# Another order for the engines' lists in a chunked RWKV-7 step, and tanh + 1 on GpSimd

## The chip, the cores and the metric

One Trainium2 chip, all 8 cores of it, one program on each. The metric is the device time of the slowest core in microseconds. Engines are named as in the profile: PE (TensorE), ACT (ScalarE), DVE (VectorE), POOL (GpSimd), SP (SyncE).

## What is computed

Two layers of a bidirectional trunk. The first holds a gated convolution and RWKV-7 time mixing, the second gated linear attention. The change touches only the RWKV-7 part, 16 heads of width 64, in two directions z over time:

```python
def step(s, inp):
    r_t, w_t, k_t, kk_t, a_t, v_t = inp
    s_kk = einsum('zbhvk,zbhk->zbhv', s, kk_t)
    s = s * w_t[..., None, :] - s_kk[..., :, None] * (kk_t * a_t)[..., None, :] + v_t[..., :, None] * k_t[..., None, :]
    return s, einsum('zbhvk,zbhk->zbhv', s, r_t)
```

Here `w` is the decay, exp(-exp(-softplus(-w_raw) - 0.5)), which is exp(-0.6065 sigmoid(w_raw)), `a` is a sigmoid, and both come from small low-rank products (lora). A sigmoid is had as (tanh(x/2) + 1)/2; the halves are folded into later constants, so that tanh + 1 (`sig`) is what stands in the code. The outputs of both directions are added, normalised and gated.

## The kernel before

Each core holds 2048 tokens. The RWKV part runs over four chunks `c` of four heads (stages w0 to w3). A chunk begins with projections and the end of the chunk before; then come five gate units on their own, and then 34 steps, i = -2 to 31. A step works on one block of 64 tokens per direction, for four (direction, pair of heads) units at once, 128 partitions holding two heads. The recurrence inside a block is solved in matrix form: the inverse of a unit triangular 64x64 matrix is built as a product of six factors, by repeated squaring.

Four things are under way in step i (`LEAD` is 7):

- Block i itself. `z0` (state and values into the block), ACT's copy of it, `uu` (the inverse times `z0`), ACT's copy, `ss` (new state sums) and `oo` (outputs); DVE's `dd` and `sb` make the next state, POOL's `xs` the decayed old one. The output is copied by ACT (`ob`, i below 16) or, from i = 16 on, added by DVE.
- Block a = i + 1, the later half of its inverse. A level k squares the power: PE's `lv`, copied by ACT's `pp`. A sum k multiplies it into the product: PE's `lt`, added by DVE's `tk`. Before, `pe_level` (line 675) issues both; levels 2 to 4 and sums 2 to 5 of block a lie in step i.
- Block b = i + 2. Its scores `scb` and `sck` share one PSUM bank (SCX) and are masked by DVE; `n0` is the first power, `bkt` the transposed operands, copied by ACT. Levels 0 and 1 and sum 1 follow in the same step; the start value of the product is POOL's `tk0` (tick 'tk' of POOL).
- Gate unit n = i + 7. PE's `lora`, ACT's two tanh (`th`, `ta`) and affine step `gg`, DVE's `sig`, scan `cs`, `t1b`, `bo` and `pr`, ACT's exponentials `en` and `ep`, POOL's `km`, `ff` (and `wle` for one direction), `ko`, `ao`, `ro`, and the bonus: eight small matmuls (`bon`) with DVE's copy or sum. `lora` and the bonus share the bank PJ.

What sets the order is written out by hand: each engine has one list per step (`pe_step` line 749, `act_step` 917, `dve_step` 1138, `pool_step` 1298), and executes it strictly in that order. Waits on semaphores stand in front of the operations; `claim` (line 295) makes PE wait until a PSUM bank has been read. Banks of the levels (IA) and sums (IT) alternate between even and odd blocks, and `bkt` and the levels of one block use the same IA bank; `n0` and the sums share IT. Gate buffers (TH, TA, GG, CSU, KM, T1B, EN) are single, so each unit's writer waits for the reader of the unit before. `pool_wk` (568) and `pool_w2` issue the weight loads of the next chunk from POOL's queue, between steps. SP stores the final states after POOL's `out`, once in four steps.

Of the kernel before, what the change touches and what calls it, by code (L numbers as in the profile page):

```python
# [118 lines left out]
def program(nc, ticks):  # L119
# [555 lines left out]
    def pe_level(pe, c, g, k):  # L675

        s = g % 2
        ia, it = IA[s], IT[s]
        if k == 0:
            pe.wait_ge('dve', 'n0', c, g)  # L680
            pe.wait_ge('dve', 'scb', c, g)
            claim(pe, ia, ('act', 'pp', c, g, 0))
            for u in range(4):
                for o in range(2):
                    for h in range(2):
                        nt, nn = SCB[g % 3][hs(h), u, 0:64], N0[s][hs(h), u, :]
                        m = mm(pe, PS[ia][hs(h), u * 128 + o * 64:u * 128 + (o + 1) * 64], nn if o else nt, nt if o else nn, True, True)
            m.then_inc(*pe.tick('lv', c, g, 0))
            return
# [2 lines left out]
        if k < 5:
            claim(pe, ia, ('act', 'pp', c, g, k))
            for u in range(4):
                for o in range(1 if k == 4 else 2):
                    for h in range(2):
                        a, at = pk[hs(h), u, 0:64], pk[hs(h), u, 64:128]
                        m = mm(pe, PS[ia][hs(h), u * 128 + o * 64:u * 128 + (o + 1) * 64], a if o else at, at if o else a, True, True)
            m.then_inc(*pe.tick('lv', c, g, k))
# [1442 lines left out]
```

## Time and profile before

| | us |
|---|---|
| median of 3 runs | 2370.26 (2368.85 to 2444.13) |
| the profiled execution | 2364.04 |
| its span, slowest core (4) | 2362.5 |
| spans of the 8 cores | 2354.1 to 2362.5 |
| mean granted clock of the cores | 0.831 to 0.845 |

A line in the trace can be that of a helper: L273 is every matmul, L277 every plain copy by ACT, L287 every tensor_tensor, L290 every scalar_tensor_tensor; the operation is then known by its tiles, shape and place in the list.

### The profile page before, as it was taken

Reading aid. Unit: us, or ns where it says so; the run is one execution under the profiler, and the core shown is the slowest. Engines: PE = TensorE matmul, PEld = TensorE weight load, DVE = VectorE, ACT = ScalarE, POOL = GpSimd, SP = SyncE. Lnnn points to the kernel's source line nnn. Section 1 sums busy time; section 2 is a strip of 40 time slices with the busy share of each in tenths; the row PEclk is TensorE's granted clock in tenths of the full one; section 3 lists DMA queues with packets and bytes.
Section 4 is the critical chain, followed back from the end, with each engine's and each line's share of the span. In section 5 each row is a group of like instructions: output and inputs, shape, how many; then the busy total and the mean of one; then the engine's idle time right before and its main releaser. Section 6 shows DMA issues by size and latency. Waiting matters only on the chain.

```text
span 2362.5 us, 88013 instructions; the slowest of 8 cores (2354.1 to 2362.5 us)
## 1 busy us (share of the span) xinstructions
PE 1766.0 (75%) x35222; PEld 1182.9 (50%) x35304; DVE 1487.0 (63%) x3023; ACT 1210.9 (51%) x2492; POOL 1028.4 (44%) x1395
## 2 busy tenths in 40 slices
PE   1599999767777857777776777785777759798656
PEld 0244444456665536667445666653666634244332
DVE  1577543377776657777646787665777775465446
ACT  2432210566664446766535776544776623464443
POOL 0433321365663346664336666244666431145320
PEclk9999999877777967777885787796878769898878
DMA  9355436011000002000000100000000063310502
GB/s 262 106 129 134 95 73 158 2 19 19 8 9 12 5 2 33 18 9 9 8 5 16 31 9 8 13 5 2 10 13 9 9 165 114 65 37 27 125 10 89
DMA packets 40834, 110.61 MB, mean 47 GB/s; under 512 B 4304, under 2 KB 10960, under 8 KB 37232
## 3 DMA queue, kind: packets, MB, share of 16 engines
q1 hardware_dynamic: 28288, 73.90, 9.8%
q0 software_dynamic: 12144, 31.07, 8.2%
q8 instruction: 286, 4.69, 0.8%
q14 instruction: 116, 0.95, 0.1%
HBM read 110.85 MB, written 25.17 MB: 58 GB/s over the span
## 4 chain that ended last, share of the span: by engine, by line
PE 54%; issue 13%; DVE 13%; ACT 12%; POOL 4%; DMA 2%; DVEq 0%; ACTq 0%; SPq 0%; POOLq 0%
PE ps L273 54%; ACT E L277 5%; DVE E L287 4%; POOL E L287 3%; DVE E L290 3%; DMA E<-ada 2%; DVE G L287 1%; DVE T L1589 1%; DVE E L284 1%; POOL G L287 1%; POOL T L287 1%; DVE HT L281 1%; ACT E L895 1%; ACT E L906 0%; DVE RSG L1723 0%
## 5 line engine op out<-in xcount | busy, mean ns | idle before, releaser
L273 PE MATMUL ps<-E 64*64 64x64 bf16 (+1 forms) x22592 | 747.1, 218 | 212.2 <-ACT E L277 116.3
L273 PEld LDWEIGHTS ps<-E 64*64 64x64 bf16 x22592 | 655.2, 128 | 301.2 <-issue 293.5
L277 ACT ACTIVATE E<-ps 128x512 bf16<-128x512 f32 (+2 forms) x1088 | 535.3, 520 | 420.1 <-PE ps L273 407.2
L287 POOL TENSOR_TENSOR E<-G,E 128x256 f32<-128x256 bf16 (+2 forms) x276 | 235.1, 852 | 392.0 <-ACT E L895 312.4
L287 DVE TENSOR_TENSOR E<-ps,E 128x256 bf16<-128x256 f32 (+1 forms) x704 | 303.3, 443 | 141.7 <-PE ps L273 131.4
L273 PE MATMUL ps<-G,E 64*64 64x64 bf16 (+1 forms) x3544 | 296.9, 230 | 40.0 <-DVE BON L1105 18.2
L287 DVE TENSOR_TENSOR E<-ps,CB 128x512 bf16<-128x512 f32 (+1 forms) x400 | 228.7, 598 | 113.4 <-PE ps L273 112.8
L273 PE MATMUL ps<-HT,E 128*128 128x512 bf16 x1189 | 269.2, 384 | 32.8 <-ACT E L277 12.5
L273 PEld LDWEIGHTS ps<-G,E 64*64 64x64 bf16 (+1 forms) x3544 | 204.9, 126 | 68.2 <-issue 56.2
L273 PE MATMUL ps<-HT,G 128*128 128x512 bf16 x803 | 202.3, 399 | 10.8 <-ACT E L867 5.1
L273 PEld LDWEIGHTS ps<-HT,E 128*128 128x128 bf16 x1216 | 119.1, 99 | 177.7 <-issue 42.5
L273 PEld LDWEIGHTS ps<-HT,G 128*128 128x128 bf16 x832 | 81.8, 102 | 121.7 <-issue 46.1
L273 PE MATMUL ps<-IDB,E 64*64 64x64 bf16 (+1 forms) x2656 | 91.6, 209 | 66.0 <-DVE E L287 52.7
L287 POOL TENSOR_TENSOR E<-E,FT 128x256 f32<-128x256 f32 x128 | 108.3, 846 | 72.9 <-DVE E L287 65.7
L290 DVE SCALAR_TENSOR_TENSOR E<-E 128x256 bf16<-128x256 f32 x128 | 55.2, 431 | 133.8 <-ACT E L907 132.5
L287 POOL TENSOR_TENSOR FT<-E,MSK 128x4 f32<-128x4 f32 x128 | 54.5, 426 | 157.9 <-ACT E L907 157.3
L273 PE MATMUL ps<-ONEB,E 64*64 64x1 bf16 x1024 | 43.9, 182 | 101.0 <-DVE E L290 100.7
L273 PEld LDWEIGHTS ps<-IDB,E 64*64 64x64 bf16 (+1 forms) x2656 | 73.1, 123 | 90.4 <-issue 88.8
L273 PE MATMUL ps<-OB,E 128*128 128x512 bf16 x501 | 110.6, 379 | 1.5 <-DVE G L290 0.9
L287 POOL TENSOR_TENSOR E<-E,ID 128x256 bf16<-128x256 bf16 x128 | 85.2, 666 | 58.9 <-DVE E L287 56.6
L277 ACT ACTIVATE G<-ps 128x512 bf16<-128x512 f32 (+1 forms) x138 | 68.4, 499 | 74.7 <-PE ps L273 73.8
L1058 DVE TENSOR_TENSOR_SCAN E<-CB,E 128x256 f32<-128x256 bf16 x128 | 95.4, 745 | 13.2
(176 smaller groups left out, 2731.2 us busy)
## 6 DMA issues: line engine op xcount, KB each, us to landing
E<-ada SPq DMA_DIRECT2D x48, 512.0 KB, 5.9
x<-G SPq DMA_DIRECT2D x48, 256.0 KB, 2.1
G<-xT SPq DMA_DIRECT2D x8, 1024.0 KB, 21.7
E<-ewt POOLq DMA_DIRECT2D x32, 256.0 KB, 9.6
G<-ewt POOLq DMA_DIRECT2D x32, 256.0 KB, 4.0
G<-x SPq DMA_DIRECT2D x8, 1024.0 KB, 9.9
E<-ewout POOLq DMA_DIRECT2D x2, 2048.0 KB, 18.1
o_wkv<-E SPq DMA_DIRECT2D x32, 128.0 KB, 1.8
```

Source lines behind the costliest of these rows:

```text
L273: return pe.h.matmul(out, lhsT, rhs, start=start, stop=stop)
L277: return act.h.activation(out=out, in_=in_, func=ACT.Copy)
L281: return e.h.tensor_scalar(out=out, in0=a, scalar1=s1, scalar2=s2, op0=op0, op1=op1)
L284: return e.h.tensor_scalar(out=out, in0=a, scalar1=s1, scalar2=None, op0=op0)
L287: return e.h.tensor_tensor(out=out, in0=a, in1=b, op=op)
L290: return e.h.scalar_tensor_tensor(out=out, in0=a, scalar=s, in1=b, op0=op0, op1=op1)
L895: act.h.activation(out=GG, in_=TA, func=ACT.Identity, bias=HW[:, 40 + jj:41 + jj], scale=HW[:, 32 + jj:33 + jj]).then_inc(*act.tick('gg', ...
L1058: dve.h.tensor_tensor_scan(out=CSU, data0=CB[:, B_RS:B_RS + 256], data1=TH, initial=0.0, op0=ALU.mult, op1=ALU.add).then_inc(*dve.tick('cs ...
L1589: dve.h.tensor_tensor_scan(out=Ta[:], data0=CB[:, B_RST:B_RST + 512], data1=Tb[:], initial=0.0, op0=ALU.mult, op1=ALU.add).then_inc(*dve.t ...
```

## The change

Every engine gets a new list for the step; some helpers are split so that their parts can be placed apart (`pe_level` into `pe_lv` and `pe_lt`; `n0` and `oo` out of `pe_sck` and `pe_so`; the two tanh, the two exponentials; `pr` out of `dve_b2`; POOL's four operand products).

- PE's list now begins with sum 2 of block a, and `scb` (of block i + 3), `z0` (of i + 1), the bonus of unit n, sum 5 of block a and level 2 of block b stand at its end. `bkt` stands ahead of `sck`, `oo` behind level 4.
- DVE adds sum 5 and the output of the block before in the next step (third and fifth in its list), which is why it has a step 32. `pr` stands ahead of `bo`.
- tanh + 1 (`sig`) goes from DVE to POOL, first in its list; then `xs` (for this block, not the next), `tk0`, `out` (one step later), `km`, `ro`, `ko`, `ao`, `ff`.
- ACT has `z0` of the next block and `ob` at the end, the second exponential behind the copy of level 4.
- Waits that follow from this: PE's `scb` waits for `ao` in place of `ro`; `en` waits for `ff` or `wle` in place of `ro`; the scan waits for POOL's `sig`.
- Four gate units stand ahead of the steps instead of five, and the steps run from -3.

`ok(j)` is 0 <= j < 32. The diff, cut to the lists and the changed waits:

```diff
...
     def pe_scb(pe, c, g):
         pe.wait_ge('dve', 'bo', c, 4 * (g // 4) + 3)
-        pe.wait_ge('pool', 'ro', c, 4 * (g // 4) + 3)
+        pe.wait_ge('pool', 'ao', c, 4 * (g // 4) + 3)
...
+    ok = lambda j: 0 <= j < 32
+
     def pe_step(pe, c, i):
         a, b, n = i + 1, i + 2, i + LEAD
-        A, B, C, N = a >= 0 and a < 32, b < 32, i >= 0, n < 32
-        pe_z0(pe, c, i) if C else None
-        pe_scb(pe, c, b) if B else None
-        pe_bonus(pe, c, n - 1) if n <= 32 else None
-        pe_level(pe, c, a, 2) if A else None
-        pe_u(pe, c, i) if C else None
-        pe_lora(pe, c, n) if N else None
-        pe_sck(pe, c, b) if B else None
-        pe_level(pe, c, a, 3) if A else None
-        pe_so(pe, c, i) if C else None
-        pe_bkt(pe, c, b) if B else None
-        pe_level(pe, c, a, 4) if A else None
-        pe_level(pe, c, b, 0) if B else None
-        pe_level(pe, c, a, 5) if A else None
-        pe_level(pe, c, b, 1) if B else None
+        pe_lt(pe, c, a, 2) if ok(a) else None
+        pe_lora(pe, c, n) if ok(n) else None
+        pe_bkt(pe, c, b) if ok(b) else None
+        pe_sck(pe, c, b) if ok(b) else None
+        pe_u(pe, c, i) if ok(i) else None
+        pe_n0(pe, c, b) if ok(b) else None
+        pe_lt(pe, c, a, 3) if ok(a) else None
+        pe_lv(pe, c, a, 3) if ok(a) else None
+        pe_so(pe, c, i) if ok(i) else None
+        pe_lv(pe, c, b, 0) if ok(b) else None
+        pe_lt(pe, c, a, 4) if ok(a) else None
+        pe_lv(pe, c, a, 4) if ok(a) else None
+        pe_oo(pe, c, i) if ok(i) else None
+        pe_lv(pe, c, b, 1) if ok(b) else None
+        pe_lt(pe, c, b, 1) if ok(b) else None
+        pe_scb(pe, c, b + 1) if ok(b + 1) else None
+        pe_z0(pe, c, i + 1) if ok(i + 1) else None
+        pe_bonus(pe, c, n) if ok(n) else None
+        pe_lt(pe, c, a, 5) if ok(a) else None
+        pe_lv(pe, c, b, 2) if ok(b) else None
...
-            for n in range(1, LEAD - 2):
+            for n in range(1, LEAD - 3):
                 pe_lora(pe, c, n)
                 pe_bonus(pe, c, n - 1)
-            for i in range(-2, 32):
+            pe_bonus(pe, c, LEAD - 4)
+            for i in range(-3, 32):
                 pe_step(pe, c, i)
...
-    def act_exps(act, c, n):
+    def act_en(act, c, n):
         act.wait_ge('dve', 'cs', c, n)
         if n or c:
             prev = (c, n - 1) if n else (c - 1, 31)
             act.wait_ge('dve', 'bo', *prev)
-            act.wait_ge('pool', 'ro', *prev)
+            act.wait_ge('pool', 'wle' if UZ[prev[1] % 4][0] == 0 else 'ff', *prev)
         else:
             act.wait_ge('pool', 'en0')
         cs = CSU.rearrange("p (q t) -> p q t", t=64)
         act.h.activation(out=EN[0][:, :, 1:65], in_=cs, func=ACT.Exp, scale=-HLAM).then_inc(*act.tick('en', c, n))
+
+    def act_ep(act, c, n):
+        cs = CSU.rearrange("p (q t) -> p q t", t=64)
         act.h.activation(out=EN[1][:, :, 1:65], in_=cs, func=ACT.Exp, scale=HLAM).then_inc(*act.tick('ep', c, n))
 
...
         a, b, n = i + 1, i + 2, i + LEAD
...
-        act_gate(act, c, n) if N else None
-        act_pp(act, c, a, 3) if A else None
-        act_gg(act, c, n) if N else None
...
-        act_pp(act, c, b, 0) if B else None
-        act_exps(act, c, n) if N else None
-        act_pp(act, c, b, 1) if B else None
+        act_pp(act, c, a, 2) if ok(a) else None
+        act_th(act, c, n) if ok(n) else None
+        act_bkt(act, c, b) if ok(b) else None
+        act_uu(act, c, i) if ok(i) else None
+        act_ta(act, c, n) if ok(n) else None
+        act_pp(act, c, a, 3) if ok(a) else None
+        act_gg(act, c, n) if ok(n) else None
+        act_pp(act, c, b, 0) if ok(b) else None
+        act_en(act, c, n) if ok(n) else None
+        act_pp(act, c, a, 4) if ok(a) else None
+        act_ep(act, c, n) if ok(n) else None
+        act_pp(act, c, b, 1) if ok(b) else None
+        act_z0(act, c, i + 1) if ok(i + 1) else None
+        act_ob(act, c, i) if 0 <= i < 16 else None
...
-    def dve_cum(dve, c, n):
-        dve.wait_ge('act', 'th', c, n)
-        ts1(dve, TH, TH, 1.0, ALU.add).then_inc(*dve.tick('sig', c, n))
-        dve.wait_ge('dve', 'sig', c, n)
+    def dve_scan(dve, c, n):
+        dve.wait_ge('pool', 'sig', c, n)
...
     def dve_step(dve, c, i):
         a, b, n = i + 1, i + 2, i + LEAD
...
-        dve_bon(dve, c, n - 1) if n <= 32 else None
-        dve_tk(dve, c, a, 2) if A else None
...
-        dve_tk(dve, c, a, 3) if A else None
-        dve_cum(dve, c, n) if N else None
-        if C:
...
-            dve_sb(dve, c, i + 1) if i < 31 else None
-        dve_tk(dve, c, a, 4) if A else None
-        dve_b1(dve, c, n) if N else None
-        if C and i >= 16:
-            dve.wait_ge('pe', 'oo', c, i)
-            dve.wait_ge('act', 'ob', c, 31 - i)
-            o = Oa[:, 31 - i:i + 1:2 * i - 31]
-            tt(dve, o, o, PS[CH1][:, 0:256].rearrange("p (k a v) -> p k a v", k=2, a=2), ALU.add).then_inc(*dve.tick('ob', c, i))
-        dve_b2(dve, c, n) if N else None
-        dve_tk(dve, c, a, 5) if A else None
-        dve_tk(dve, c, b, 1) if B else None
+        dve_bon(dve, c, n - 1) if LEAD - 3 < n <= 32 else None
+        dve_scb(dve, c, b) if ok(b) else None
+        dve_tk(dve, c, i, 5) if ok(i) else None
+        dve_tk(dve, c, a, 2) if ok(a) else None
+        dve_ob(dve, c, i - 1) if 17 <= i < 33 else None
+        dve_sck(dve, c, b) if ok(b) else None
+        dve_n0(dve, c, b) if ok(b) else None
+        dve_tk(dve, c, a, 3) if ok(a) else None
+        dve_scan(dve, c, n) if ok(n) else None
+        dve_dd(dve, c, i) if ok(i) else None
+        dve_b1(dve, c, n) if ok(n) else None
+        dve_sb(dve, c, i + 1) if 0 <= i < 31 else None
+        dve_tk(dve, c, a, 4) if ok(a) else None
+        dve_pr(dve, c, n) if ok(n) else None
+        dve_b2(dve, c, n) if ok(n) else None
+        dve_tk(dve, c, b, 1) if ok(b) else None
...
-            for n in range(LEAD - 2):
-                dve_cum(dve, c, n)
+            for n in range(LEAD - 3):
+                dve_scan(dve, c, n)
                 dve_bon(dve, c, n - 1) if n else None
                 dve_b1(dve, c, n)
                 dve_b2(dve, c, n)
+                dve_pr(dve, c, n)
+            dve_bon(dve, c, LEAD - 4)
             dve_sb(dve, c, 0)
-            for i in range(-2, 32):
+            for i in range(-3, 33):
                 dve_step(dve, c, i)
...
+
+    def pool_sig(pool, c, n):
+        pool.wait_ge('act', 'th', c, n)
+        ts1(pool, TH, TH, 1.0, ALU.add).then_inc(*pool.tick('sig', c, n))
...
     def pool_step(pool, c, i):
-        a, b, n = i + 1, i + 2, i + LEAD
...
-        pool_km(pool, c, n) if N else None
-        pool_xs(pool, c, i + 1) if C and i < 31 else None
-        pool_out(pool, c, i) if C and i % 4 == 3 else None
-        pool_opnd(pool, c, n) if N else None
+        b, n = i + 2, i + LEAD
+        pool_sig(pool, c, n) if ok(n) else None
+        pool_xs(pool, c, i) if 1 <= i < 32 else None
+        pool_tk0(pool, c, b) if ok(b) else None
+        pool_out(pool, c, i - 1) if 0 < i < 32 and i % 4 == 0 else None
+        pool_km(pool, c, n) if ok(n) else None
+        pool_ro(pool, c, n) if ok(n) else None
+        pool_ko(pool, c, n) if ok(n) else None
+        pool_ao(pool, c, n) if ok(n) else None
+        pool_ff(pool, c, n) if ok(n) else None
+        pool_out(pool, c, 31) if i == 31 else None
...
-            for n in range(LEAD - 2):
+            for n in range(LEAD - 3):
+                pool_sig(pool, c, n)
                 pool_km(pool, c, n)
-                pool_opnd(pool, c, n)
+                pool_ro(pool, c, n)
+                pool_ko(pool, c, n)
+                pool_ao(pool, c, n)
+                pool_ff(pool, c, n)
             pool_xs(pool, c, 0)
-            for i in range(-2, 32):
+            for i in range(-3, 32):
...
```

## Rows read from the trace of the kernel before

**Rows 1.** the page, part 1: busy time, share of the span, instructions

```profile
PE 1766.0 (75%) x35222; PEld 1182.9 (50%) x35304; DVE 1487.0 (63%) x3023; ACT 1210.9 (51%) x2492; POOL 1028.4 (44%) x1395
```

**Rows 2.** windows over 30 steps of each chunk, with their sum

```profile
core 4: us, PE busy (x) PEld busy (x) DVE busy (x) ACT busy (x) POOL busy (x), PEclk, DMA share, GB/s
...
886.03:1137.27 251.24, 194.00 (x6662) 169.68 (x6663) 183.89 (x460) 165.88 (x376) 141.98 (x220) 0.74 0.09 17
...
sum 993.36, PE 756.10 PEld 658.42 DVE 734.09 ACT 663.56 POOL 564.39; mean PE 189.03 PEld 164.61 DVE 183.52 ACT 165.89 POOL 141.10
```

**Rows 3.** windows over one step at each clock level, scan to scan

```profile
560.70:567.98 7.28, 4.53 (x195) 3.77 (x192) 6.31 (x17) 5.80 (x14) 5.85 (x9) 1.00 0.06 20
1332.10:1342.70 10.60, 8.32 (x240) 7.35 (x239) 6.31 (x16) 6.32 (x15) 6.08 (x11) 0.50 0.23 42
```

**Rows 4.** timeline of DVE in the full-clock step; start, us, operation, [idle before]

```profile
561.81 0.43 DVE L287 TENSOR_TENSOR E<-E,FT 128x256 bf16<-128x256 f32 x1
...
562.48 0.50 DVE L290 SCALAR_TENSOR_TENSOR E<-E,G 128x256 f32<-128x256 f32 x1
563.16 0.43 DVE L290 SCALAR_TENSOR_TENSOR E<-E 128x256 bf16<-128x256 f32 x1 [0.17 <-ACT E L907]
563.50 0.51 DVE L290 SCALAR_TENSOR_TENSOR E<-E,VEC,OB 128x256 bf16<-128x256 f32 x1
563.93 0.74 DVE L287 TENSOR_TENSOR E<-ps,E 128x256 bf16<-128x256 f32 x2
...
566.32 1.02 DVE L287 TENSOR_TENSOR E<-ps,CB 128x512 bf16<-128x512 f32 x2 [0.59 <-PE ps L273]
...
567.59 0.28 DVE L284 TENSOR_SCALAR E<-E 128x256 f32<-128x256 f32 x1
567.98 0.69 DVE L1058 TENSOR_TENSOR_SCAN E<-CB,E 128x256 f32<-128x256 bf16 x1
```

**Rows 5.** timeline of PE in the same step, its longest waits

```profile
561.28 0.44 PE L273 MATMUL ps<-E 64*64 64x64 bf16 x16 [0.42 <-ACT E L277]
562.71 0.72 PE L273 MATMUL ps<-E 64*64 64x64 bf16 x34 [0.99 <-DVE E L287]
...
564.16 0.29 PE L273 MATMUL ps<-ONEB,E 64*64 64x1 bf16 x8 [0.27 <-DVE E L290]
...
565.49 0.38 PE L273 MATMUL ps<-G,E 128*128 128x256 bf16 x2 [0.21 <-DVE BON L1105]
```

**Rows 6.** timeline of POOL in the same step

```profile
560.70 1.15 POOL L287 TENSOR_TENSOR E<-G,E 128x256 f32<-128x256 bf16 x1 [2.11 <-ACT E L895]
...
564.02 0.68 POOL L287 TENSOR_TENSOR E<-E 128x256 bf16<-128x256 f32 x1
```

**Rows 7.** timeline of ACT in the same step

```profile
561.82 0.60 ACT L277 ACTIVATE E<-ps 128x512 bf16<-128x512 f32 x1
...
565.97 0.47 ACT L882 ACTIVATE E<-ps,HW 128x256 f32<-128x256 f32 x1 [0.21 <-PE ps L273]
```

**Rows 8.** groups of POOL in the second chunk's steps; count, busy us, mean ns

```profile
L576 POOL DMA_DIRECT2D G<-ewt x8 | 4.7, 593 | 0.0
...
L1296 POOL COPY E<-E 128x128 f32<-128x128 f32 x7 | 2.3, 323 | 0.0
```

**Rows 9.** timelines of POOL and of DVE after the last chunk

```profile
1930.34 1.90 POOL L287 TENSOR_TENSOR E<-G,BON 128x1024 f32<-128x1024 bf16 x1 [1.23 <-DVE E L287]
1934.43 2.69 POOL L287 TENSOR_TENSOR G<-G,GST 128x1024 f32<-128x1024 f32 x1 [2.19 <-DVE G L287]
1937.10 1.20 POOL L284 TENSOR_SCALAR NGB<-VEC 128x8 f32<-128x8 f32 x1
...
1935.47 2.73 DVE L287 TENSOR_TENSOR E<-G,E 128x1024 bf16<-128x1024 f32 x1
...
1939.44 1.23 DVE L287 TENSOR_TENSOR E<-G,E 128x1024 bf16<-128x1024 f32 x1
```

**Rows 10.** windows over four start-up units of the second chunk

```profile
839.90:863.09 23.19, 3.49 (x40) 1.68 (x38) 11.67 (x24) 10.11 (x22) 13.77 (x21) 0.54 0.00 1
```

More of the change, by code:

```diff
@@ L681, in pe_level, with pe_lt @@
             pe.wait_ge('dve', 'scb', c, g)
[L682 to L689, printed above, removed]
+        else:
+            pe.wait_ge('act', 'pp', c, g, k - 1)
+        pk = PP[s][(k - 1) % 2]
+        claim(pe, ia, ('act', 'pp', c, g, k))
+        for u in range(4):
+            for o in range(1 if k == 4 else 2):
+                for h in range(2):
+                    if k == 0:
+                        at, a = SCB[g % 3][hs(h), u, 0:64], N0[s][hs(h), u, :]
+                    else:
+                        a, at = pk[hs(h), u, 0:64], pk[hs(h), u, 64:128]
+                    m = mm(pe, PS[ia][hs(h), u * 128 + o * 64:u * 128 + (o + 1) * 64], a if o else at, at if o else a, True, True)
+        m.then_inc(*pe.tick('lv', c, g, k))
+    def pe_lt(pe, c, g, k):
+        s = g % 2
+        it = IT[s]
         pk = PP[s][(k - 1) % 2]
         pe.wait_ge('act', 'pp', c, g, k - 1)
[L692 to L699, printed above, removed]
         pe.wait_ge('pool', 'tk', c, g) if k == 1 else pe.wait_ge('dve', 'tk', c, g, k - 1)
@@ L915, in act_pp, with act_z0, act_uu, act_bkt @@
             acopy(act, PP[g % 2][k % 2][:, :, 0:64], ia[:, :, 0:64]).then_inc(*act.tick('pp', c, g, k))
+    def act_z0(act, c, i):
+        act.wait_ge('pe', 'z0', c, i)
+        acopy(act, Z0, u4(PS[CH0][:, 0:256], 64)).then_inc(*act.tick('z0', c, i))
+    def act_uu(act, c, i):
+        act.wait_ge('pe', 'uu', c, i)
+        acopy(act, UU, u4(PS[CH0][:, 256:512], 64)).then_inc(*act.tick('uu', c, i))
+    def act_bkt(act, c, b):
+        act.wait_ge('pe', 'bkt', c, b)
+        if b < 3 and c:
+            act.wait_ge('dve', 'wy', c - 1, 7)
+        acopy(act, BKT[b % 3], PS[IA[b % 2]][:].rearrange("p (u o t) -> p u o t", u=4, o=2)).then_inc(*act.tick('bkt', c, b))
@@ L970, in act_wkv @@
             act_end(act, c - 1) if c else None
-            act_gate(act, c, 0)
+            act_th(act, c, 0)
+            act_ta(act, c, 0)
             act_gg(act, c, 0)
-            for n in range(1, LEAD - 2):
-                act_gate(act, c, n)
+            for n in range(1, LEAD - 3):
+                act_th(act, c, n)
+                act_ta(act, c, n)
                 act_gg(act, c, n)
-                act_exps(act, c, n - 1)
-            act_exps(act, c, LEAD - 3)
-            for i in range(-2, 32):
+                act_en(act, c, n - 1)
+                act_ep(act, c, n - 1)
+            act_en(act, c, LEAD - 4)
+            act_ep(act, c, LEAD - 4)
+            for i in range(-3, 32):
                 act_step(act, c, i)
@@ L1136, in z4, with dve_scb, dve_sck @@
         return ap.rearrange("p (z a) t -> p z a t", z=2)
+    def dve_scb(dve, c, b):
+        dve.wait_ge('pe', 'scb', c, b)
+        if b >= 3:
+            dve.wait_ge('pe', 'oo', c, b - 3)
+        elif c:
+            dve.wait_ge('dve', 'wy', c - 1, 7)
+        tt(dve, z4(SCB[b % 3]), z4(u4(PS[SCX][:], 128)), mkB(), ALU.mult).then_inc(*dve.tick('scb', c, b))
+    def dve_sck(dve, c, b):
+        dve.wait_ge('pe', 'sck', c, b)
+        tt(dve, z4(SCK[b % 3]), z4(u4(PS[SCX][:], 128)), mkB(), ALU.mult).then_inc(*dve.tick('sck', c, b))
@@ new lines, in dve_n0, with dve_dd @@
+    def dve_n0(dve, c, b):
+        dve.wait_ge('pe', 'n0', c, b)
+        tt(dve, z4(N0[b % 2]), z4(u4(PS[IT[b % 2]][:, 0:256], 64)), mkN(), ALU.mult).then_inc(*dve.tick('n0', c, b))
+    def dve_dd(dve, c, i):
+        dve.wait_ge('pe', 'ss', c, i)
+        dve.wait_ge('pool', 'xs', c, i)
+        if i % 4 == 1 and i > 4:
+            dve.wait_ge('pool', 'out', c, i // 4 - 1)
+        elif i == 1 and c:
+            dve.wait_ge('pool', 'out', c - 1, 7)
+        tt(dve, DS[i % 2], XS[i % 2], PS[CH0][:, 0:256], ALU.add).then_inc(*dve.tick('dd', c, i))
```

99 lines of the change are left out of this document (44 added, 55 removed).

## The prediction

> **What bounds the kernel now.** I read the page first. No engine is full: PE is busy 75% of the span, DVE 63%, ACT 51%, POOL 44% [rows 1]. That is the picture of engines handing work round. Next the windows, because the change is confined to the recurrent steps. From the `sb` of one step to the next, 30 times in each of the four chunks, 120 steps take 993.36 us, 8.28 us each. Per step DVE is busy 734.09/120 = 6.12 us, ACT 5.53, POOL 4.70, PE 6.30, at a granted clock near 0.78 [rows 2]. Single steps show two populations: one at the full clock takes 7.28 us with PE busy 4.53, one wholly at the lower of the two levels (1.2 GHz) takes 10.60 us with PE busy 8.32; DVE is busy 6.31 in both [rows 3]. So at the full clock the floor of a step is the DVE list, and 7.28 - 6.31 = 0.97 us are DVE's gaps; at the lower level PE is the longest list.
>
> Then the timelines of that 7.28 us step, to see what makes the gaps. DVE stands still 0.17 us for the second exponential, and 0.59 us for matmuls (the `sck` scores) [rows 4]. PE stands still longest four times: 0.42 us before level 0 (ACT must first empty the bank of `bkt`, issued two matmul groups earlier), 0.99 before the last sum of the older block (DVE's sum 4), 0.27 before the bonus (DVE's `pr`), 0.21 before lora (DVE's copy of the bonus, which sits behind sum 5, sum 1 and `scb`) [rows 5]. Each time a producer has been issued just ahead of its consumer on the in-order PE. POOL idles 2.11 us until ACT's `gg` comes [rows 6].
>
> **The change part by part.** Nothing is removed; some 20 PE groups, 14 ACT, 16 DVE and 7 POOL operations per step are put in another order, and one 128x256 fp32 tensor_scalar moves from DVE to POOL. I walk a full-clock step of the new lists, with each operation's duration as in [rows 4 to 7]: DVE sums 0.42 (0.33 start to start, as two take 0.74), masks 0.69, scan 0.69, ACT copies of 512 columns 0.60, tanh 0.47. The links come from the same timelines: about 0.3 us from a group's last matmul to its copy, 0.15 from an ACT or DVE end to PE.
>
> Zero is the first matmul of sum 2. PE goes on with lora, `bkt` and `sck`; `sck` needs only DVE's `scb`, now second in its list, so it starts at 0.7 and DVE can mask it at 1.3 almost without a gap (the 0.59 falls to about 0.15). `uu` waits for sum 5, which now comes third on DVE (0.9), and starts at 1.0. Level 3 waits for sum 2 and starts at 1.5; state sums `ss` wait for ACT's copy of `uu` and start at 2.1; level 0 at 2.5 finds its bank long empty, as `bkt` was moved before it; sum 4 starts at 3.0; level 1 waits for its copy and starts at 4.0; the bonus waits for `pr` at 5.2; then sum 5 and level 2, and the next sum 2 at 5.9, 0.15 after DVE's sum 1. On ACT: copy 2 at 0.1, tanh 0.75 to 1.2, copy 3 at 2.3, `gg` done 3.4, `en` 3.8, `ep` done 4.8. On POOL: tanh + 1 from 1.4 to 1.9, `xs`, `tk0`, `km` 3.6 to 4.5, then `ro`, `ko`, `ao`, `ff` until 7.2, which is 1.3 in the next step, just when the next tanh arrives. On DVE scan starts at 2.6, `pr` ends at 5.1, `bo` and sum 1 end at 5.8. The lists close at 5.9 us, DVE with hardly a gap. The PE stalls of 0.42 and 0.99 are gone; the waits for `pr` and sum 1 stay.
>
> The walk leaves collisions out, so I size the step by the DVE list: busy 6.31, less 0.28 for the moved operation [rows 4], plus 0.17 for the added output (one sum of 0.33, in half of the steps; this one had none), plus gaps of 0.30 in place of 0.97: 6.50 us at the full clock.
>
> *The moved operation.* No tensor_scalar of this size runs on POOL before. From below, a copy of 128x128 takes 0.32 [rows 8], from above the 128x8 tensor_scalar took 1.20 us [rows 9], and with 256 columns it might be 1.9. I take 0.5, near the copy, as the 1.20 has another cause (next). At 1.9 the scan would start 1.3 us later, 0.7 of it beyond what waits in front of it: 7.2 us a step.
>
> *What POOL's fuller list meets.* In the stretch after the last chunk [rows 9] DVE's 128x1024 sum with both inputs in SBUF takes 2.73 us beside a POOL operation and 1.23 alone; POOL's of 1.90 takes 2.69 beside DVE; and the 128x8 one ends 0.10 us after the DVE operation that covers it. The two engines take turns, yet only for the part in which data move: the POOL operation that lost was longer by 0.79 us although DVE's ran 0.94 us beside it, 0.15 us being free. `km` shows it within a step, 1.15 us over the scan [rows 6]. DVE's operations of this kind are scan, `t1b`, `bo`, `pr` and `sb`, 0.69 + 0.50 + 0.43 + 0.51 + 0.43 = 2.5 us a step [rows 4]. Today POOL idles for over a third of the time and they mostly miss; in the new lists both engines are nearly full. Some of that is inside the 6.31 already; my 0.30 of gaps is all the further price I allow.
>
> The Trainium skill's "SBUF — State Buffer", section "SBUF: two separate sides", says that DVE and GpSimd share a port pair as an exclusive lock, held for the whole instruction, which the loser waits out. The two pairs agree that they exclude each other [rows 9]; they disagree on the whole of the instruction, by those 0.15 us. Strictly by the page nothing would overlap, the 7.95 us under the first rival below, and the whole would come to 2344.
>
> *The clock.* With 6.50 at full clock and, by the 10.60 us step less its shortened stalls, some 9.0 at the lower level (PE busy 8.32 and 0.7 of waits), the mean depends on the share of time f at the lower level. Before it is 0.44 (clock 0.78), and 1/(0.56/7.3 + 0.44/10.6) = 8.5 against 8.28 measured, so the reckoning is fair. The low level goes with sparse matmuls: a start-up stretch with PE busy 3.49 of 23.19 us shows 0.54 [rows 10]. The new step holds the same matmuls in less time without the sparse tail of stalls; I take 0.92, f = 0.15: 1/(0.85/6.50 + 0.15/9.0) = 6.79 us. (f = 0 and f = 0.44 give 6.5 and 7.4.)
>
> *Start of each chunk.* One of five units ahead of the steps becomes a light step. The units took 23.19/4 = 5.8 us [rows 10]. Their scan followed the previous `ep` by `bo`, `pr` and tanh + 1 (0.43 + 0.51 + 0.28 = 1.2 us [rows 4]); now tanh + 1 stands behind POOL's `ro`, `ko`, `ao`, `ff` of that unit (four by some 0.65, `ko` being 0.68 [rows 6], 2.6 us) and takes 0.5 itself, with the links some 3.4. Four units by 3.4 - 1.2 = 2.2 is +8.8 us, less some 3.8 as the first steps shorten with the rest: +5 a chunk, +20 in all. Nothing covers this. Between -5 (if the next tanh was the later one anyway) and +35.
>
> *DMA.* POOL's 10 weight loads a chunk stay at their steps, issued after the step's list, 0.59 us each [rows 8]; they hid in POOL's idle time, and uncovered cost at most 40 x 0.59 = 24 us. I take none: `sig` has 0.7 us of slack, and the chunk that needs them comes hundreds of microseconds later. The stores of `out` move a step later, with SP idle.
>
> *Sum.* The profiled execution took 2364.04 us (span 2362.5), 0.3% under the median 2370.26, so I keep its scale. 2364 - 120 x (8.28 - 6.79) + 20 = 2364 - 179 + 20 = 2205; I say 2200.
>
> **The rivals.**
> *POOL and DVE take turns through most of the step.* POOL's 5.85 us [rows 3], less the about 0.9 of waiting that `km`, `xs`, `out` and `ff` contain, are 4.95; with tanh + 1 at 0.5 and DVE's 2.5, 7.95 if nothing overlapped, 7.4 if each exclusion spares only part of the fixed cost. 2364 - 120 x 0.88 + 20 = 2280. For it: the stretched pairs [rows 9]. Against: POOL's fixed part demonstrably overlaps.
> *No difference.* The ring `pr`, bonus, sum 5, level 2, sum 2 stays, and `uu` now waits for sum 5, `en` for `ff`. If these eat the gaps, a step stays near 8.1: 2364 - 22 + 20 = 2360. Against: the stalls of 0.42 and 0.99 lose their cause.
> *The clock falls, and the kernel is slower.* The new order spreads the matmuls evenly, and the dense run between bonus and sum 4 is broken up. If that keeps PE at the lower level, every step is a PE step of 9.0 us: 2364 + 86 + 20 = 2470. It decides where f passes 0.77, a granted clock below 0.62 in the steps, where the mean passes 8.28. Against: matmuls per microsecond rise.
>
> **How the numbers follow.** Forecast 0.60; taking turns 0.20; no difference 0.12; clock 0.08. A measurement here can tell about 2% from no change. The first two are faster by more: 0.80 / 0.12 / 0.08. The range runs from 2100 (5.9 us a step, the bare walk) to 2340 (7.9), which takes in the costs at their upper ends and half of the no-difference case.
>
> **What would show it.** Right: `sb` to `sb` 6.5 to 7.1 us; DVE busy over 85% of a step; no PE stall before level 0 or sum 5; POOL's longest idle under 1 us; clock of the steps about 0.9; scans of the start-up 7 to 8 us apart. Wrong: POOL busy over 95% with operations stretched beyond 0.8 us (turns); PE still waiting 1 us in one place; a step clock below 0.7; tanh + 1 over 1 us.

## The result, and the profile after

The changed kernel takes 2291.8 us (median of 4 runs, 2289.15 to 2300.06) against 2371.06 for the kernel before on the same chip, a ratio of 0.9675, 95% interval 0.9642 to 0.9707. Ratios and intervals, here and below, leave out executions in which the cores of a die showed a lower granted clock and a longer time (one of the four of the kernel before, 2444.13 us). It is faster by 3.3%, about 78 us, where 170 had been forecast. The measured time lies inside the range of 2100 to 2340, but less than half of the gain came, and the profile shows that the reasons are not those of the forecast's sum.

First the page of the changed kernel, part 1 (busy time, share of the span, instructions), beside [rows 1]:

```profile
PE 1700.6 (74%) x35304; PEld 1120.3 (49%) x35304; DVE 1531.5 (67%) x2895; ACT 1196.7 (52%) x2492; POOL 1090.5 (48%) x1523
```

PE's share has hardly moved (75 to 74%), DVE's has risen from 63 to 67%. Then the windows over the 30 steps of each chunk, `sb` to `sb`, as in [rows 2]:

```profile
core 7: us, PE busy (x) PEld busy (x) DVE busy (x) ACT busy (x) POOL busy (x), PEclk, DMA share, GB/s
...
875.52:1101.93 226.41, 173.98 (x6655) 151.68 (x6657) 197.81 (x436) 161.11 (x377) 154.75 (x244) 0.88 0.10 19
...
sum 904.91, PE 686.67 PEld 599.09 DVE 784.60 ACT 646.88 POOL 613.50; mean PE 171.67 PEld 149.77 DVE 196.15 ACT 161.72 POOL 153.38
```

A step takes 904.91/120 = 7.54 us, against 8.28 before and 6.79 forecast: 120 x 0.75 = 90 us, the whole miss. The granted clock of the second chunk's steps rose from 0.74 to 0.88. DVE is busy 784.60/120 = 6.54 us a step where it was 6.12, although an operation of 0.29 us has left it. The groups of DVE in the second chunk's steps say what became longer (count, busy us, mean ns of one, idle time ahead of them). Before:

```profile
L290 DVE SCALAR_TENSOR_TENSOR E<-E 128x256 bf16<-128x256 f32 x25 | 10.7, 428 | 20.4 <-ACT E L907 20.1 <-DVE E L290 0.3
L284 DVE TENSOR_SCALAR E<-E 128x256 f32<-128x256 f32 x24 | 7.0, 293 | 0.0
```

After:

```profile
L290 DVE SCALAR_TENSOR_TENSOR E<-E 128x256 bf16<-128x256 f32 x25 | 21.3, 853 | 0.0
L1092 DVE TENSOR_TENSOR_SCAN E<-CB,E 128x256 f32<-128x256 bf16 x24 | 20.9, 873 | 0.0
L287 DVE TENSOR_TENSOR E<-E,FT 128x256 bf16<-128x256 f32 x31 | 19.9, 640 | 1.0 <-DVE E L287 0.5
```

`bo` (the first line of each fence) went from 428 to 853 ns, the scan from 691 to 873 and the state's product `sb` from 425 to 640. All have their inputs in SBUF and now run beside POOL; that this is the reason is tested below for `bo`. The moved tanh + 1, 293 ns on DVE, takes 850 on POOL:

```profile
L284 POOL TENSOR_SCALAR E<-E 128x256 f32<-128x256 f32 x24 | 20.4, 850 | 25.2 <-ACT E L896 21.2 <-DVE G L287 4.0
```

The Trainium skill's "GPSIMD Engine Reference", section "Engine selection", says that one-input elementwise work runs at roughly line rate there; this row, 2.9 times DVE's time for the same shape, disagrees.

The summed waits of PE over the same stretches (us in total, times, longest) name a second thing. Before:

```profile
PE ps L273 <- ACT E L277: 24.5, 52, 0.7
PE ps L273 <- issue: 14.1, 19, 1.9
```

After:

```profile
PE ps L273 <- issue: 29.0, 38, 1.8
...
PE ps L273 <- ACT E L277: 4.2, 18, 0.4
```

The waits for ACT's copies have gone from 24.5 to 4.2 us, as the new order promised. But "issue", time in which PE waited for nothing that the profile shows, doubled to 29.0 us, about 1 us a step. In the timeline such a stall stands in the middle of a group of matmuls that have no wait between them:

```profile
935.27 1.07 PE L273 MATMUL ps<-E 64*64 64x64 bf16 x36
...
937.80 0.21 PE L273 MATMUL ps<-G,E 64*64 64x64 bf16 x1 [1.46 <-issue]
937.81 0.27 PE L273 MATMUL ps<-E 64*64 64x64 bf16 x4
```

PE stops for 1.46 us in the middle of such a group. Counting PE's instructions in the trace from one such stall to the next gives 256, within two, or a multiple of it. The DMA queues of the stretch show a queue that carries instructions (packets, MB, share):

```profile
q8 instruction: 54, 0.88, 1.6%
```

54 pieces of 16 KB in 226.41 us, on average one per 4.19 us. In the same stretch the trace has 6655 matmuls, 6657 weight loads and 502 semaphore instructions of PE: 13814 instructions, which is 54 times 256, or 461 a step. So the pieces are PE's. The Trainium skill's "Runtime: NRT & Kernel Launch", section "Instruction fetch mechanics", has instruction memory refilled in blocks of 16 KiB, 256 instructions; this trace agrees. The page also calls the cost of crossing a block mostly hidden, and the runs below show where it is not.

### The profile page after: what moved, and what is told of

It reads as the page before. It is cut to its first block, busy times and chain, and to the rows that moved or that the text cites. A ratio compares the mean times of both kernels' runs of the same rounds, so it can differ in the third digit from the quotient of the medians.

```text
span 2291.9 us, 88507 instructions; the slowest of 8 cores (2278.6 to 2291.9 us)
## 1 busy us (share of the span) xinstructions
PE 1700.6 (74%) x35304; PEld 1120.3 (49%) x35304; DVE 1531.5 (67%) x2895; ACT 1196.7 (52%) x2492; POOL 1090.5 (48%) x1523
## 4 chain that ended last, share of the span: by engine, by line
PE 52%; issue 15%; DVE 13%; ACT 9%; POOL 7%; DMA 2%; DVEq 0%; SPq 0%; ACTq 0%; POOLq 0%
PE ps L273 52%; DVE E L287 4%; POOL E L287 4%; DVE E L290 3%; DMA E<-ada 2%; ACT E L277 2%; DVE G L287 1%; DVE T L1668 1%; POOL E L284 1%; POOL T L287 1%; POOL G L287 1%; DVE HT L281 1%; DVE E L1092 1%; ACT E L914 0%; ACT E L925 0%
## 5 line engine op out<-in xcount | busy, mean ns | idle before, releaser
L273 PE MATMUL ps<-E 64*64 64x64 bf16 (+1 forms) x22592 | 670.8, 207 | 190.3 <-issue 89.7
L277 ACT ACTIVATE E<-ps 128x512 bf16<-128x512 f32 (+2 forms) x1088 | 555.6, 522 | 320.0 <-PE ps L273 309.4
L273 PEld LDWEIGHTS ps<-E 64*64 64x64 bf16 x22592 | 591.1, 119 | 250.0 <-issue 232.4
L273 PEld LDWEIGHTS ps<-G,E 64*64 64x64 bf16 (+1 forms) x3544 | 191.4, 116 | 87.7 <-issue 77.5
L284 POOL TENSOR_SCALAR E<-E 128x256 f32<-128x256 f32 x128 | 108.6, 849 | 210.9 <-ACT E L896 172.9
L287 POOL TENSOR_TENSOR E<-OB,E 128x256 bf16<-128x256 bf16 x128 | 94.5, 738 | 114.4 <-ACT E L929 103.4
L273 PE MATMUL ps<-IDB,E 64*64 64x64 bf16 (+1 forms) x2656 | 90.6, 208 | 60.1 <-DVE E L287 51.6
L287 POOL TENSOR_TENSOR E<-E,ID 128x256 bf16<-128x256 bf16 x128 | 107.5, 840 | 46.0 <-DVE E L287 46.0
L290 DVE SCALAR_TENSOR_TENSOR E<-E 128x256 bf16<-128x256 f32 x128 | 97.4, 761 | 40.4 <-ACT E L929 39.9
L287 POOL TENSOR_TENSOR E<-E,FT 128x256 f32<-128x256 f32 x128 | 84.8, 663 | 66.2 <-DVE E L287 65.6
L896 ACT ACTIVATE E<-ps,HW 128x256 f32<-128x256 f32 x128 | 60.5, 473 | 106.1 <-PE ps L273 101.5
```

Of the source, the lines that this page charges most:

```text
L273: return pe.h.matmul(out, lhsT, rhs, start=start, stop=stop)
L277: return act.h.activation(out=out, in_=in_, func=ACT.Copy)
L284: return e.h.tensor_scalar(out=out, in0=a, scalar1=s1, scalar2=None, op0=op0)
L287: return e.h.tensor_tensor(out=out, in0=a, in1=b, op=op)
L290: return e.h.scalar_tensor_tensor(out=out, in0=a, scalar=s, in1=b, op0=op0, op1=op1)
```

## The experiments

Three theories were set against each other. **T**: DVE, stretched by POOL, holds the step. **P** (R2 in the first four expectations): PE's own list, its columns, waits and clock, holds it. **F**, formed only after the first four runs: PE's instructions arrive too slowly, and the step cannot be shorter than its number of pieces times some 4 us. A fourth, R1, that the 0.85 us of tanh + 1 on POOL hold the step, stands only in the first expectations.

All ratios are to the kernel before on the same chip, with 95% intervals. Steps are quoted from the slowest core, `sb` to `sb` over 30 steps of the second chunk. The eight cores of one execution differ in this number, from 7.48 to 7.64 us in the changed kernel, and the same kernel on another chip gave 7.64 for its slowest core where 7.55 stands here. So differences below some 0.15 us a step between two runs mean nothing.

**Where tanh + 1 stands.** Three edits of one operation. The changed kernel with it back on DVE (`pool_sig` is gone from POOL's lists):

```
 def dve_scan(dve, c, n):
-    dve.wait_ge('pool', 'sig', c, n)
+    dve.wait_ge('act', 'th', c, n)
+    ts1(dve, TH, TH, 1.0, ALU.add).then_inc(*dve.tick('sig', c, n))
+    dve.wait_ge('dve', 'sig', c, n)
```

> The kernel after, with tanh + 1 back on DVE in front of the scan; everything else in the new order. Theory T (DVE is the bound of a step, and POOL's reads of SBUF stretch DVE's two-input operations by about 1 us a step): DVE gets 0.28 us more to do and the scan has no POOL hop; a step goes from 7.5 to 7.6-7.8 us, the start of each chunk is 6 us shorter, total 2280-2310. Rival R1 (the 0.85 us that tanh + 1 takes on POOL, with its two links, is what holds the step at 7.5): a step falls to 7.1 or less, total below 2240. Rival R2 (PE's ring of waits or its clock holds the step): no change of the step, total 2265.

Measured: 2287.29 us, ratio 0.9605 [0.9586, 0.9623], step 7.70 us: in T's ranges, and R1 is out. The kernel before with only that operation moved to POOL, first in its list:

> The kernel before, with only tanh + 1 moved to POOL, first in its list. T: DVE has gaps there and gains nothing from 0.28 us less; the chain tanh, tanh + 1, scan, exponentials grows by 0.85 + 0.3 - 0.4 us, so a step gets 0.2 to 0.6 us longer and the start of each chunk 6 to 8 us longer: 2410-2470. R1: as T, nearer to 2470. R2: the steps unchanged, only the starts longer, 2395-2400.

Measured: 2415.67 us, ratio 1.0139 [1.0119, 1.0159], step 8.51 us. The total lies at T's lower edge; the step grew by 0.13 us (8.37 before; as the median of the cores over four chunks 8.27 to 8.39), less than T's 0.2. And the changed kernel with it on ACT (an Identity with a bias of 1):

> The kernel after, with tanh + 1 on ACT (Identity with a bias of one, behind the second tanh). T: the step loses only the collisions that tanh + 1 itself made and those of a POOL list that starts 0.85 us earlier; 7.3-7.5 us a step, the starts 5 us shorter, total 2245-2275. R1: a step at 7.1 or less, total below 2230. R2: 2265-2275, as only the starts change.

Measured: 2283.30 us, ratio 0.9583 [0.9559, 0.9607], step 7.71 us. All three missed here: T and P both had 2275 at most, and T a step of 7.3 to 7.5. The part of the change that moves the operation is a loss by itself, and the new order without it is at least as fast. In the changed kernel the loss sits in the start of each chunk. The timeline of DVE in the changed kernel's start has the scans at

```profile
824.83 0.69 DVE L1092 TENSOR_TENSOR_SCAN E<-CB,E 128x256 f32<-128x256 bf16 x1 [0.77 <-POOL E L284]
...
833.35 1.08 DVE L1092 TENSOR_TENSOR_SCAN E<-CB,E 128x256 f32<-128x256 bf16 x1 [2.35 <-POOL E L284]
...
841.23 1.09 DVE L1092 TENSOR_TENSOR_SCAN E<-CB,E 128x256 f32<-128x256 bf16 x1 [2.33 <-POOL E L284]
...
848.99 1.08 DVE L1092 TENSOR_TENSOR_SCAN E<-CB,E 128x256 f32<-128x256 bf16 x1 [2.21 <-POOL E L284]
```

some 7.8 us apart from the second on, each behind an idle time of 2.2 to 2.4 us that POOL's tanh + 1 ends; before they were 5.8 apart [rows 10]. In the steps of the changed kernel its place hardly matters.

**Without the products' collisions.** POOL's `ro`, `ko` and `ao` become memsets. This leaves out the three operand products; POOL's other operations stay.

```
-tt(pool, q4(op[:, 3, :]), q4(KM), ekb(z), ALU.mult)
+pool.h.memset(op[:, 3, :], 0.0)
```

> The kernel after, with POOL's three operand products ro, ko and ao left out and replaced by setting their tiles to zero (three memsets, which read nothing). T: DVE's bo falls back from 0.85 to 0.43 us and pr from 0.67 to 0.5, DVE busy from 7.0 to about 6.4 us a step, the step from 7.5 to 6.8-7.0, total 2210-2235. R1: tanh + 1 keeps its length and place, a step at 7.3-7.5, total 2265-2290. R2: no change, 2285-2295.

Measured in two runs: 2273.89 us, ratio 0.9549 [0.9526, 0.9572]. The window over the steps:

```profile
864.12:1089.55 225.43, 166.48 (x6642) 145.35 (x6638) 181.72 (x436) 159.05 (x375) 120.72 (x244) 0.92 0.10 19
```

DVE is busy 6.06 us a step in place of 6.59, and `bo` takes 413 ns again:

```profile
L290 DVE SCALAR_TENSOR_TENSOR E<-E 128x256 bf16<-128x256 f32 x25 | 10.3, 413 | 0.0
```

Not all collisions are gone: the scan still takes 807 ns and `sb` 637, the latter beside POOL's `km`. But 0.53 us a step of DVE's work has left, and yet the step is 7.51 us, where the changed kernel's is 7.55, against T's 6.8 to 7.0. Theory T, on its own, fell here. The total fell all the same, mostly in the starts of the chunks: first scan to first step takes 864.12 - 817.80 = 46.3 us here and 50.7 in the changed kernel. What the DVE list gave up came back as stalls of PE, whose "issue" waits grew from 29.0 to 42.3 us:

```profile
PE ps L273 <- issue: 42.3, 45, 2.3
```

That, and the 256 instructions between stalls, is where F comes from.

**Fewer instructions, the same columns.** Leaves out the transposed powers and the second transposed operand; the masks are scaled by 1/16.

```
-for o in range(2):
-    for h in range(2):
-        m = mm(pe, PS[ia][hs(h), u * 128 + o * 64:u * 128 + (o + 1) * 64], ...)
+for h in range(2):
+    m = mm(pe, PS[ia][hs(h), u * 128:(u + 1) * 128], ...)
```

> Base: the changed kernel, 7.54 us from state to state, 92% of TensorE's records before and after it 226 matmuls a step. Here levels 0 to 3 and the transposes of the operands issue one matmul of 128 columns in place of two of 64: the columns stay, 40 of 226 matmuls a step go, each with its weight load (about 80 of 468 instructions). Leaves out: the transposed powers and the second transposed operand are no longer what they should be; the masks are scaled by 1/16 to keep the numbers small. Theory F (TensorE's instructions come in pieces of 16 KB, 256 of them, one every 4.2 us in the steps, and TensorE runs dry between two): 388 instructions are 1.52 pieces, 6.3 us by the fetch alone, so VectorE (7.0 us busy per step with the collisions) is next and the step is 6.8 to 7.1 us; the total falls by 50 to 90 us. Rival P (the matmuls' columns, TensorE's waits and the clock hold the step): the columns and the waits are the same, the step stays 7.4 to 7.6 us. Rival T (VectorE with its collisions): stays 7.5.

Measured: 2255.22 us, ratio 0.9475 [0.9459, 0.9492].

```profile
865.08:1082.02 216.94, 169.73 (x5460) 141.94 (x5456) 197.20 (x436) 159.21 (x374) 155.62 (x244) 0.91 0.11 19
```

```profile
PE ps L274 <- issue: 16.8, 30, 1.9
```

The step is 216.94/30 = 7.23 us, 0.32 shorter than the changed kernel's, a little above F's 6.8 to 7.1, and the pieces come 44 to the stretch, on average every 4.93 us. P and T said no change. PE is busy 0.14 us a step less (5.80 to 5.66), and its "issue" waits, the larger part, fell by 0.41 (29.0 to 16.8 us over 30 steps); part of that came back as waits for DVE.

**More instructions, the same columns.** The mirror, with nothing left out:

```
-m = mm(pe, PS[SCX][hs(h), u * 128:(u + 1) * 128]..., opnd(u, g)(h, 2), opnd2(u, g, h), True, True)
+for o in range(2):
+    m = mm(pe, PS[SCX][hs(h), u * 128 + o * 64:...], opnd(u, g)(h, 2), opnd(u, g)(h, o), True, True)
```

> The mirror of it, nothing left out: the 16 score matmuls of 128 columns a step become 32 of 64 columns, 32 more instructions a step (468 to 500) at the same columns and waits. Theory F: 500/256 pieces at 4.1 to 4.2 us are 8.0 to 8.2 us, so the step grows by 0.4 to 0.6 us and the total by 50 to 75 us against the changed kernel (ratio to the kernel before about 0.99). Rivals P and T: 7.5 to 7.6 us a step, total within 15 us of the changed kernel's (ratio 0.97).

Measured: 2360.09 us, ratio 0.9896 [0.9873, 0.9920], against 0.9675 for the changed kernel: 2.2% of the time lost to 16 more matmuls a step. Over the four chunks the step is 7.99 us, at F's lower edge (7.98 to 8.03 on the eight cores); the changed kernel's is 7.54. The second chunk's window, its "issue" waits and its pieces:

```profile
923.32:1159.30 235.98, 173.31 (x7135) 152.70 (x7131) 194.45 (x436) 161.32 (x377) 152.85 (x245) 0.88 0.10 18
```

```profile
PE ps L273 <- issue: 44.4, 49, 1.8
```

```profile
q8 instruction: 57, 0.93, 1.7%
```

57 in 235.98 us, every 4.14 us: the interval has stayed, their number has grown. The split hardly made PE busier: 173.31 us here and 173.98 in the changed kernel; as the median of the cores 5.90 and 5.75 us a step. It lengthened the waits without a name, from 29.0 to 44.4 us, by more than the stretch grew (9.6 us).

**The same split in the kernel before.** The same edit of the score matmuls.

> The kernel before with its 16 score matmuls of 128 columns a step split into 32 of 64, as was done to the changed kernel (there +0.4 us a step and 0.022 of the total). Nothing left out. Theory F: the kernel before takes a piece of 256 instructions only every 4.65 us where 4.1 are possible, so it has room for 28 more instructions: 500/256 pieces at 4.1 us are 8.0 us, below its 8.28; the step grows by 0 to 0.3 us, ratio to before 1.00 to 1.013. Rival (a matmul and its weight load cost their time on TensorE wherever they stand, no fetch needed): +0.4 us a step as in the changed kernel, ratio 1.018 to 1.025.

Measured: 2396.54 us, ratio 1.0073 [1.0048, 1.0097], a third of what it cost in the changed kernel. It lies in F's range and below the rival's; the step went from 8.27 to 8.46 us (median of the cores, four chunks). In the kernel before a piece came every 251.24/54 = 4.65 us and PE mostly waited for other engines; with the split every 254.60/57 = 4.47. So the price of an instruction depends on the step around it. By itself this would not rule out that a matmul costs its time on PE, as waits for other engines could hide that too; the nearly unchanged busy time of the run above speaks against it.

**Fewer columns, the same instructions.** Leaves out half of the output's columns and the output's scores; masks scaled by 1/16.

```
-mm(pe, PS[CH1][hs(h), o:o + 64], opnd(u, i)(h, 1), SB[i % 2][hs(h), u, :], True, False)
+mm(pe, PS[CH1][hs(h), o:o + 32], opnd(u, i)(h, 1), SB[i % 2][hs(h), u, 0:32], True, False)
```

> The cross of it: the same number of matmuls and waits, but 1792 columns a step fewer (oo with 32 columns in place of 64, both score groups with 64 in place of 128), 0.75 us of TensorE at full clock. Leaves out: half of the output's columns and the output's scores, masks scaled by 1/16. Theory F: the step stays 7.4 to 7.6 us, TensorE's busy time falls and its stalls grow by as much. Rival P: the step falls by 0.5 to 0.75 us, to 6.8 to 7.0, total 60 to 90 us less. Rival T: 7.5.

Measured: 2315.60 us, ratio 0.9725 [0.9706, 0.9744].

```profile
880.53:1113.11 232.58, 184.25 (x6664) 160.95 (x6660) 201.12 (x436) 163.33 (x377) 150.81 (x245) 0.76 0.10 18
```

The step is 7.75 us, not shorter but 0.2 longer. P's 6.8 to 7.0 did not come, and F's 7.4 to 7.6 with less busy time of PE did not either. The cross is not a clean one: the granted clock fell from 0.88 to 0.76, so that PE was busy longer with fewer columns (184.25 us against 173.98). At one clock the columns might still have told; this run settles nothing between P and F, and the other runs speak for F.

**The stream alone.** At the end of its program PE runs 3584 matmuls with no wait, the operand rows alternating between the two halves of the array. Only the first part still has other work beside it, DVE's last operations and stores.

```
+for w, cnt in ((1, 1024), (64, 1024), (128, 1024), (256, 512)):
+    for r in range(cnt):
+        mm(pe, PS[GBK][hs(r % 2), 0:w], IDB[hs(r % 2), 0:64], BRHS[hs(r % 2), 0:w], True, True)
```

> TensorE alone after everything else of the changed kernel has ended, no waits, no other engine: 1024 matmuls of 1 column, 1024 of 64, 1024 of 128, 512 of 256, each with its weight load, all weights 64 rows. Theory F: with 1 and with 64 columns the same time per matmul, 256 instructions (128 matmuls) per 3.3 to 4.0 us, so about 28 us for 1024, with a gap of some tenths of a us at every 128th matmul; with 128 columns 1024 matmuls take 55 us and the gaps shrink or go, with 256 they are gone (512 matmuls 55 us). Rival: no gaps in any part, 1024 matmuls of 64 columns in their busy time, 24 to 28 us, and those of 1 column in much less.

Measured: 2415.30 us, a single run whose total counts for nothing. The windows over the four parts (columns as in the windows above):

```profile
2296.75:2326.14 29.39, 28.25 (x1023) 27.75 (x1025) 5.39 (x8) 0.58 (x1) 0.00 (x0) 0.50 0.22 76
2326.14:2354.56 28.42, 19.37 (x1032) 18.57 (x1029) 0.00 (x0) 0.00 (x0) 0.00 (x0) 0.92 0.02 5
2354.56:2385.36 30.80, 29.72 (x1036) 28.77 (x1031) 0.00 (x0) 0.00 (x0) 0.00 (x0) 1.00 0.02 4
2385.36:2413.25 27.89, 27.89 (x518) 27.89 (x513) 0.00 (x0) 0.00 (x0) 0.00 (x0) 1.00 0.01 2
```

With 1, 64 and 128 columns 1024 matmuls take 29.39, 28.42 and 30.80 us, so 128 of them, 256 instructions, take 3.7, 3.6 and 3.85 us. Only the part of 64 columns shows the supply as the limit. In the first part, at half the clock, and in the third PE is busy nearly all the time (28.25 and 29.72 us), so what sets their time is not told apart. In the part of 64 columns PE is busy only 19.37 us, and its timeline is a comb:

```profile
2338.37 2.21 PE L273 MATMUL ps<-G,IDB 64*64 64x64 bf16 x128 [1.53 <-issue]
2341.84 2.21 PE L273 MATMUL ps<-G,IDB 64*64 64x64 bf16 x128 [1.26 <-issue]
```

128 matmuls in 2.21 us, then 1.3 to 1.5 us of nothing, with no other engine at work. The queue has eight pieces in this part, as in the first and the third, and four in the last, one for each 128 matmuls with their weight loads:

```profile
q8 instruction: 8, 0.13, 2.0%
...
q8 instruction: 4, 0.07, 1.0%
```

With PE alone at work the queue can only be PE's. With 256 columns the stalls are gone, as 128 matmuls then take 7.0 us. F's figure for the first two parts was right, its gaps of some tenths too small. The expectation for the last two was wrong by nearly half: a matmul of 128 columns took 30 ns and not 53. That neighbours on the two halves overlap is the likely reason; no run used one half alone.

**Both taken away.** Fewer instructions and no products (what both leave out is named above).

> The run with 388 in place of 468 instructions a step (7.13 to 7.23 us from state to state, VectorE 7.05 us busy of 7.41) with GpSimd's three operand products replaced by memsets to zero as well. Leaves out: those products, the transposed powers, the second transposed operand; masks scaled by 1/16. With all of TensorE's instructions in place the same removal moved the step by less than 0.05 us. Theory F then T (with the fetch out of the way VectorE is what holds the step): VectorE's busy time falls to 6.4 to 6.5 and the step to 6.6 to 6.9 us. Rival (VectorE's share is high but the ring through TensorE and ScalarE holds the step here too): 7.1 to 7.2 as without.

Measured: 2177.95 us, ratio 0.9162 [0.9141, 0.9183].

```profile
839.52:1041.21 201.69, 159.48 (x5460) 133.10 (x5456) 180.38 (x436) 157.09 (x374) 122.84 (x244) 0.96 0.12 21
```

Two runs; the step is 6.72 us, within the 6.6 to 6.9 expected, though DVE's busy time, 6.01, fell below the expected 6.4 to 6.5. The four runs as a square (step, and DVE busy in a step, second chunk; three of the four are from different chips):

| | with the products | without |
|---|---|---|
| all instructions | 7.55 (6.59) | 7.51 (6.06) |
| 80 fewer | 7.23 (6.57) | 6.72 (6.01) |

Taking the products away gains nothing that can be told from no change while the instructions bind, and 0.51 us once they don't. Two limits stand close above each other: F first, and some 0.3 us below it one that goes with the products. DVE's stretched list (T) fits it, but the same edit also shortens POOL's list (155.62 to 122.84 us busy), and no run separates the two.

**A better place for tanh + 1.** On DVE for the seven units of each chunk's start, on POOL for the rest; nothing left out.

```
 def pool_sig(pool, c, n):
+    if n < LEAD:
+        return
```

> The changed kernel with tanh + 1 of units 0 to 6 of each chunk (the start) on VectorE ahead of its scan and of units 7 to 31 on GpSimd as in the change. Nothing left out. The start of a chunk from the first scan to the first step was 50.7 us with GpSimd and 46.6 with VectorE, the steps are 7.54 us with GpSimd: start 46.5 to 47.5 us, steps 7.5 to 7.6, total 12 to 18 us under the changed kernel's. If VectorE's extra work in the first three steps costs as much as it saves: total within 5 us of it.

Measured: 2286.63 us, ratio 0.9610 [0.9592, 0.9629]. And, on the same chip, the changed kernel itself:

> The changed kernel itself, for a direct comparison on the same chip: ratio 0.964 to 0.971 as before.

Measured: 2305.78 us, ratio 0.9700 [0.9683, 0.9717]. The mixed version beats it by 19 us, 0.9%, and the intervals don't touch; first scan to first step takes 47.0 us against 51.6, and the steps are alike (7.65 and 7.64). The version on ACT (0.9583) is as good within the intervals.

## Why the prediction was wrong

*The order's own effect: right in the main.* PE's waits for ACT's copies, among them the 0.42 us before level 0, all but went (24.5 to 4.2 us), and the clock of the steps rose (0.92 forecast, 0.88 to 0.92 in the four windows). Its waits for DVE's sums did not shrink: 5.3 us before, 5.4 after, the longest 1.0 and 1.2, so a wait like the 0.99 still occurs.

*"So at the full clock the floor of a step is the DVE list": the step that failed.* The step was sized as DVE's busy time plus 0.30 us of gaps. The gaps measured (226.41 - 197.81)/30 = 0.95 us. A limit was missing, the supply of PE's instructions: 461 of them are 1.8 pieces a step. Splitting, merging and isolating the matmuls show it. Its size is less sure than its being there. At the 4.14 to 4.19 us between pieces of the changed kernel and its nearest relatives 1.8 pieces are 7.5 us, but that interval is itself read from these steps, and the changed kernel's repeat had 229.26/53 = 4.33. By the 3.6 us of the stream alone they would be 6.5 us, less than was forecast, so a count of instructions alone would not have given 7.54.

The trace of before had the sign, 14.1 us of "issue" in 30 steps. It stood even in the one step that the prediction read. Its "PE stands still longest four times" leaves out the second longest, the one without an engine's name:

```profile
567.72 0.25 PE L273 MATMUL ps<-E 64*64 64x64 bf16 x4 [0.75 <-issue]
```

*"My 0.30 of gaps is all the further price I allow": mis-sized too.* The list was to be busy 6.20 us in a full step, 0.11 less than before; instead its mean rose by 0.42, so it is some 0.5 us off. By the means alone, 6.12 less 0.29 for the moved operation are 5.83, and 6.54 were measured, 0.7 us more. Of this 0.53 goes with the products (6.59 to 6.06); most of the rest stands in `sb` and the scan. With the full number of instructions the products were worth 0.04 us a step (7.55 to 7.51, no change that can be told), with fewer 0.51 (7.23 to 6.72). With both out of the way the step is 6.72 us, near the 6.79 of the forecast, on a kernel that leaves work out: that the two figures meet is luck.

*tanh + 1.* Taken at 0.5 us within 0.32 to 1.9; it is 0.85. In the steps this did not matter. The forecast's +5 us at the start of a chunk came out as +4.6 (first scan to first step of the second chunk: 886.03 - 839.90 = 46.1 us before [rows 2, 10], 875.52 - 824.83 = 50.7 after).

*The rival "POOL and DVE take turns"* had a step of 7.4 us and 2280 us, close to what was measured, and it is still not the cause: with 0.53 us of its collisions removed the step stayed at 7.51, and POOL is busy 613.50 of 904.91 us, 68%, not the over 95% that was to be its sign. That the measured time lies inside the forecast's range is owed to its width, not to the sum. A total that fits is no evidence for the mechanism that gave it.

*Left open.* Why pieces come every 4.1 to 4.4 us in the steps of the full instruction count where 3.6 were possible alone: these are averages, and waits for other engines may delay some, but that was not taken apart. So is what holds the step at 6.72 us once both are away. A kernel with fewer instructions and the full result was not built.

## What to carry to other kernels

Before a forecast sizes a step by its longest list, count the instructions of the engine that issues most and ask what its supply delivers; here 256 per 3.6 us with nothing else running, and one such piece per 4.1 to 4.4 us in the steps. In this kernel many small matmuls, each with its weight load, met that bound before any engine was full, and it showed as idle time ended by "issue" in the middle of a group. Read the waits without a name as carefully as the others. And test a suspected bound by taking it away alone and together with the next one: of two limits 0.3 us apart, each removal by itself showed nothing or little.

## What was not expected of the hardware

- 256 instructions of PE, 128 matmuls of 64 columns with their weight loads, take 3.6 us with nothing else running, of which PE computes 2.21.
- A one-input fp32 operation of 128x256 takes 293 ns on DVE and 850 ns on POOL.
- Matmuls on alternating halves of 64 rows came every 30 ns with 128 columns and every 54 ns with 256, at a granted clock of 1.00.
- POOL's memsets did not stretch DVE's `bo`: it takes 413 ns beside them and 853 beside the products.
- 1792 columns fewer a step, in a step that got no shorter, went with a granted clock of 0.76 in place of 0.88.
